# A Strassen feed-forward stage: first filter tap from ScalarE to VectorE, with another order of the DMA queue and of the opening

### What is the reference?

```python
def conv_ffn(h, w_in, conv_w, conv_b, w_out, pad):
    T = h.shape[1]
    u = h @ w_in
    up = jnp.concatenate([pad.astype(u.dtype), u], axis=1)
    c = conv_b + sum(up[:, j:j + T] * conv_w[j] for j in range(CONV_W))
    g, val = jnp.split(c, 2, axis=-1)
    y = (jax.nn.silu(g) * val) @ w_out
    return y, up[:, up.shape[1] - (CONV_W - 1):]
```

### Which lines change?

The first tap of the filter becomes a tensor_scalar (multiply, add) on VectorE, in front of the two that were there, in all 88 filtered tiles; ScalarE's `first_tap` goes. In SyncE's queue the store of a gated tile moves from ahead of the load of A22 to behind it, and in the opening behind the load of A12. In the opening, two of the four parts of the fourth combination are written straight into their places in `h_hi` and `h_lo` (once the direct products are done), and only two go through DRAM; GpSimd makes combination 3 behind the first difference and rest of weights of the first pair, not ahead of them; ScalarE and VectorE work through the opening in another order. The arithmetic is unchanged.

```diff
 F_ADDS = 6
+FOURTH = (3, 5, 7, 8)
 F_CHUNKS, F_JOBS = 4 + 4 * 5 + 2, 8 + 4 * 5 * 5 + 22
...
         ffr = place(U0 + 2192 + 2192, [P, T + 2])
-        t4_words = [(U0 + 4384, U0 + 4768), (S0 + 3072 + 1536 + 1152, S0 + 3072 + 1152), (U0 + 4384, U0 + 4768),
-                    (N0 + 2048 + 384, N0 + 2048)]
+        t4_words = [(S0 + 3072 + 1536 + 1152, S0 + 3072 + 1152), (U0 + 4384, U0 + 4768), (U0 + 5152, None), (N0 + 2048 + 384, None)]
         t4_raw = [place(low, [P, 384]) for low, high in t4_words]
-        t4_lo = [place(low, [P, 384], F32R) for low, high in t4_words]
-        t4_hi = [place(high, [P, 384], F32R) for low, high in t4_words]
+        t4_lo = [place(low, [P, 384], F32R) for low, high in t4_words[:2]] + [h_lo[:, k, 384:768] for k in (2, 3)]
+        t4_hi = [place(high, [P, 384], F32R) for low, high in t4_words[:2]] + [h_hi[:, k, 384:768] for k in (2, 3)]
         parts = [[hn[0], hn[1], hn[2], hn[3]], [hn[4], hn_late[0], hn_late[1], hn_late[2]]]
...
         ff_dram = nc.dram_tensor("ff_dram", [P, NFF, T], F32, kind="Internal").ap()
-        t4h_dram = nc.dram_tensor("t4_high_dram", [P, 4, 384], F32, kind="Internal").ap()
-        t4l_dram = nc.dram_tensor("t4_low_dram", [P, 4, 384], F32, kind="Internal").ap()
+        t4h_dram = nc.dram_tensor("t4_high_dram", [P, 2, 384], F32, kind="Internal").ap()
+        t4l_dram = nc.dram_tensor("t4_low_dram", [P, 2, 384], F32, kind="Internal").ap()
         oh_dram = nc.dram_tensor("out_high_dram", [P, KT, T], F32, kind="Internal").ap()
...
         comb_low, COMB_LOW = again(first_added, 9)
-        comb_stored = [again(consts_loaded, 96), again(rel_copied, 1), again(qkv_first[1], 16), again(qkv_first[2], 16)]
+        comb_stored = [again(consts_loaded, 96), again(rel_copied, 1)]
         t4_loaded, T4_LOADED = again(ident_loaded, 16)
...
         ff_stored, FF_STORED = again(rows_loaded, 16 * 13)
+        fourth_made, FOURTH_MADE = again(qkv_first[1], 16)
         blk_loaded, BLK_LOADED = dict(zip(("A11", "A12", "A21", "A22"), tok_loaded)), 16
...
                         columns_chunk(c0 + 2 * kt + half, 0, 0, w_ffn_in[l], P * kt + DFF * half)
-                for k in range(4):
+                def store_fourth(k):
+
                     sp.wait_ge(comb_low, COMB_LOW + 16 * l + 4 * k + 4)
...
                     sp.dma_start(t4l_dram[:, k, :], t4_lo[k].bitcast(F32)).then_inc(comb_stored[k][0], 16)
+
                 sp.wait_ge(chunk_done, c0 + 3)
...
                 load_block("A21", 0)
-                sp.wait_ge(comb_hn, COMB_HN + 8 * (l + 1))
+                store_fourth(0)
+                sp.wait_ge(comb_hn, COMB_HN + 8 * l + 7)
                 load_block("A22", 0)
-                store_tile(0)
+                store_fourth(1)
                 sp.wait_ge(gemm_done, g0 + 8)
...
                     sp.wait_ge(stored, before + 32 * (l + 1))
-                sp.dma_start(h_hi[:, 0:4, 384:768].bitcast(F32), t4h_dram).then_inc(t4_loaded, 16)
-                sp.dma_start(h_lo[:, 0:4, 384:768].bitcast(F32), t4l_dram).then_inc(t4_loaded, 16)
+                sp.dma_start(h_hi[:, 0:2, 384:768].bitcast(F32), t4h_dram).then_inc(t4_loaded, 16)
+                sp.dma_start(h_lo[:, 0:2, 384:768].bitcast(F32), t4l_dram).then_inc(t4_loaded, 16)
                 sp.wait_ge(chunk_done, c0 + 4)
                 load_block("A12", 0)
+                store_tile(0)
                 for n in range(PAIRS):
...
                         load_block("A21", n + 1)
-                        store_tile(n + 1)
                         sp.wait_ge(blk_done, BLK_DONE + done + 4)
                         load_block("A22", n + 1)
+                        store_tile(n + 1)
                         sp.wait_ge(blk_done, BLK_DONE + done + 7)
...
                         down_chunk(0, 0)
-                        store_tile(n + 1)
                         sp.wait_ge(blk_done, BLK_DONE + done + 4)
...
                         load_tiles(0)
+                        store_tile(n + 1)
                         sp.wait_ge(blk_done, BLK_DONE + done + 6)
...
                 if k == 3:
-                    stored, before = comb_stored[1]
+                    stored, before = comb_stored[0]
                     pool.wait_ge(stored, before + 32 * (l + 1))
...
                 block_rest("A11", 1)
+                if n == 0:
+                    combine(l, 3)
                 pool.wait_ge(blk_loaded["A22"], BLK_LOADED + 16 * (m + 1))
...
                     pool.wait_ge(blk_done, BLK_DONE + 8 * (m - 1) + 5)
+                else:
+                    pool.wait_ge(comb_made, COMB_MADE + 12 * (l + 1))
                 pool.tensor_tensor(S["S2"][2], S["A22"][2], S["S3"][2], ALU.subtract).then_inc(s_made, 1)
...
                 split(c0 + 3, ffn=l)
-                for k in range(1, 4):
-                    combine(l, k)
+                combine(l, 1)
+                combine(l, 2)
                 for n in range(PAIRS):
...
                         act.activation(t_hi[t][:, k, :], t_raw[t][:, k, :], ACT.Copy).then_inc(comb_high, 1)
-                    act.wait_ge(comb_hn, COMB_HN + 8 * l + (3, 5, 7, 8)[k])
-                    act.activation(t4_hi[k], t4_raw[k], ACT.Copy).then_inc(comb_high, 1)
-
-                def first_tap(unit, t, kind):
-
-                    n = t + NFF * kind
-                    act.wait_ge(pad_done, unit + 1)
-                    if t:
-                        act.wait_ge(ff_made, f0 + t)
-                    act.activation((cg, cv)[kind], ubuf[kind][:, 2:T + 4], ACT.Identity, scale=conv_c[l][:, n + 88:n + 89],
-                                   bias=conv_c[l][:, n + 132:n + 133]).then_inc(conv_step, 1)
+
+                def fourth_high(k):
+
+                    act.wait_ge(comb_hn, COMB_HN + 8 * l + FOURTH[k])
+                    if k >= 2:
+                        act.wait_ge(gemm_done, g0 + 8)
+                    act.activation(t4_hi[k], t4_raw[k], ACT.Copy).then_inc(fourth_made, 1)
...
                     else:
-                        stored, before = comb_stored[0]
+                        stored, before = comb_stored[1]
                         act.wait_ge(stored, before + 32 * (l + 1))
-                        stored, before = comb_stored[2]
-                        act.wait_ge(stored, before + 32 * (l + 1))
+                        act.wait_ge(comb_low, COMB_LOW + 16 * (l + 1))
                     act.activation(sig, cg, ACT.Sigmoid).then_inc(sig_done, 1)
...
                     if n == 0:
-                        stored, before = comb_stored[3]
-                        act.wait_ge(stored, before + 32 * (l + 1))
+                        act.wait_ge(comb_low, COMB_LOW + 16 * (l + 1))
                     act.wait_ge(part_done, PART_DONE + 2 * m + 1)
...
                     if n:
-                        first_tap(unit - 1, n + 1, 0)
                         first_copied(n)
...
                         made_high("S2", n + 1, 2)
-                        first_tap(unit, n + 2, 1)
                         made_high("S1", n + 1, 3)
...
                             tile_high(0, k)
-                        first_tap(unit, n + 2, 1)
                     act.wait_ge(part_done, PART_DONE + 2 * m + 2)
...
                 kept(1, 1)
-                act.wait_ge(chunk_done, c0 + 1)
                 weights_high(c0 + 2, 0)
                 kept(0, 2)
-                first_tap(u0, 0, 0)
                 weights_high(c0 + 3, 0)
+                kept(1, 2)
                 combined_high(0)
-                kept(1, 2)
+                fourth_high(0)
                 kept(2, 0)
-                first_tap(u0 + 1, 0, 1)
                 combined_high(1)
                 kept(2, 1)
+                fourth_high(1)
                 kept(2, 2)
                 combined_high(2)
-                kept(3, 0)
-                combined_high(3)
-                kept(3, 1)
                 loaded_high("A11", 0)
...
                 made_high("S3", 0, 1)
+                combined_high(3)
+                kept(3, 0)
+                loaded_high("A22", 0)
+                kept(3, 1)
+                fourth_high(2)
+                fourth_high(3)
+                made_high("S2", 0, 2)
+                kept(3, 2)
+                made_high("S1", 0, 3)
                 sigmoid(0, u0 + 1)
-                loaded_high("A22", 0)
-                kept(3, 2)
-                made_high("S2", 0, 2)
                 first_copied(0)
-                made_high("S1", 0, 3)
-                first_tap(u0 + 2, 1, 0)
                 loaded_high("A12", 0)
-                first_tap(u0 + 3, 1, 1)
                 made_high("S4", 0, 4)
...
                 weights_high(c0 + 5, 0)
-                first_tap(u0 + NU - 1, NFF - 1, 0)
                 sigmoid(NFF - 1, u0 + NU - 1)
...
                     dve.wait_ge(comb_made, COMB_MADE + 12 * l + 3 * k + 3)
-                    if k == 2:
-                        stored, before = comb_stored[0]
-                        dve.wait_ge(stored, before + 32 * (l + 1))
```

(40 more changed lines are left out.)

### Where does the old version spend its time?

One profiled execution on the slowest core, in us unless ns is written; L12 is line 12 of the kernel. 1 busy time (PEld: TensorE's weight loads), 2 busy tenths in 40 slices (PEclk: granted clock), 3 DMA queues, 4 the chain that ended last, 5 costly groups with the idle time before them and its releaser, 6 DMA issues. The chain is left out here.

```text
span 3321.2 us, 47554 instructions
## 1 busy us (share of the span) xinstructions
PE 3024.7 (91%) x18469; PEld 2905.4 (87%) x18469; DVE 2152.7 (65%) x3217; ACT 1317.2 (40%) x2678; POOL 1570.7 (47%) x975
## 2 busy tenths in 40 slices
PE   7999999896999998999987999999798889899998
PEld 6888888896999988999976888889798888899997
DVE  6666666256778877334776777754777878743475
ACT  4555555233333333112340666642333333311243
POOL 2222122225778774222334777752587778522231
PEclk8999999898999999999998999999899999999999
DMA  5222223212222224211104112321212222332111
GB/s 111 68 74 68 69 63 124 66 32 80 62 72 63 63 69 146 99 58 60 38 24 125 36 52 57 102 72 39 75 61 63 65 68 62 122 106 85 59 40 60
DMA packets 284366, 237.37 MB, mean 71 GB/s; under 512 B 29988, under 2 KB 266228, under 8 KB 284148
## 3 DMA queue, kind: packets, MB, share of 16 engines
q1 hardware_dynamic: 269336, 220.43, 22.5%
q10 hardware_dynamic: 14812, 13.97, 1.3%
HBM read 170.20 MB, written 64.16 MB: 71 GB/s over the span
## 5 line engine op out<-in xcount | busy, mean ns | idle before, releaser
L1152 PE MATMUL ps<-t,t 128*128 128x384 f32 (+1 forms) x4760 | 1614.1, 339 | 177.5 <-ACT t L2132 85.4
L1154 PE MATMUL ps<-t,t 128*128 128x384 f32 (+1 forms) x4760 | 1579.3, 332 | 0.0
L1153 PE MATMUL ps<-t,t 128*128 128x384 f32 (+1 forms) x4760 | 1578.8, 332 | 0.0
L1152 PEld LDWEIGHTS ps<-t,t 128*128 128x128 f32 x4760 | 914.5, 192 | 219.7 <-POOL t L938 116.6
L1153 PEld LDWEIGHTS ps<-t,t 128*128 128x128 f32 x4760 | 915.7, 192 | 1.0 <-issue 0.2
L1154 PEld LDWEIGHTS ps<-t,t 128*128 128x128 f32 x4760 | 914.2, 192 | 0.0
L938 POOL TENSOR_TENSOR t<-t,t 128x512 fp32r<-128x512 f32 x280 | 553.1, 1998 | 9.4
L894 POOL TENSOR_TENSOR t<-t,t 128x1024 fp32r<-128x1024 f32 x101 | 252.7, 2502 | 489.5 <-ACT t L1805 486.1
L2035 ACT ACTIVATE t<-t 128x512 fp32r<-128x512 f32 x320 | 193.7, 623 | 320.6 <-DMA t<-in_w_ffn_in 253.0
L2680 DVE SCALAR_TENSOR_TENSOR t<-t,t,t 128x1090 f32<-128x1090 f32 x88 | 178.9, 2033 | 199.7 <-ACT t L2031 195.2
L2742 DVE TENSOR_TENSOR t<-t,ps 128x384 f32<-128x384 f32 (+1 forms) x240 | 126.4, 531 | 279.6 <-PE ps L1154 279.6
(11 more groups left out here) (192 smaller groups left out, 4049.3 us busy)
## 6 DMA issues: line engine op xcount, KB each, us to landing
t<-in_w_ffn_in SPq DMA_DIRECT2D x160, 256.0 KB, 2.9
ff_dram<-t SPq DMA_DIRECT2D x44, 544.0 KB
t<-ff_dram SPq DMA_DIRECT2D x44, 544.0 KB, 6.4
t<-in_w_ffn_out SPq DMA_DIRECT2D x44, 512.0 KB, 3.5
t<-in_w_qkv_a SPq DMA_DIRECT2D x24, 512.0 KB, 4.0
t<-in_w_ple_gate SPq DMA_DIRECT2D x16, 512.0 KB, 3.9
out<-t SPq DMA_DIRECT2D x32, 192.0 KB, 2.1
t<-in_w_o_a SPq DMA_DIRECT2D x8, 512.0 KB, 4.1
```

The lines of the kernel that those rows point to most:

```text
L1152: pe.matmul(out, a_hi, b_hi, start=start, stop=False, skip_group_check=True)
L1153: pe.matmul(out, a_hi, b_lo, start=False, stop=False, skip_group_check=True)
L1154: return pe.matmul(out, a_lo, b_hi, start=False, stop=stop, skip_group_check=True)
```

### How fast was the old version?

| | us |
|---|---|
| time, median of 3 (3314.1 to 3318.29) | 3314.47 |
| the profiled execution's own time | 3322.99 |
| its span | 3321.2 |
| busy: TensorE matmul | 3024.7 |
| busy: VectorE | 2152.7 |
| busy: GpSimd | 1570.7 |
| busy: ScalarE | 1317.2 |

### What did the forecast say?

The prediction took a loop through the store, A22's load and ScalarE's tap to bound the pairs, and VectorE after the change: 3314.5 - 44 (pairs) - 12 (openings) = 3258 us, between 3205 and 3302.

### Faster or slower?

New time over old: 0.967, so faster.

The changed kernel takes 3205.81 us (median, 3204.33 to 3208.12), against 3314.5 us before: a ratio of 0.967 with a 95% interval of 0.9653 to 0.9687, or 109 us less. The profiled span falls from 3321.2 to 3204.1 us, by 117 us.

What follows compares the result with a forecast made beforehand.

Steps and rivals of the forecast that it cites:

- The limit: In the feed-forward pairs: a loop through the store, A22's load, ScalarE's first tap and VectorE sets the 24.8 us period.
- The load's own estimate: In the pairs: A22's load, put ahead of the store in SyncE's queue, leaves an estimated 5 us earlier.
- What the tap costs: In the pairs: two taps added to VectorE's work cost 1.2 to 1.8 us each, 3.0 us a pair.
- Contention with GpSimd: In the pairs: more of VectorE's work runs beside GpSimd, costing 0.5 us a pair.
- The sum: Over the kernel: 4.6 - 3.0 - 0.5 leaves 1.1 us a pair, 44 us in 40 pairs, plus 12 us from openings.
- the openings: Ahead of the two feed-forward stages: a gain of 6 us a layer, 12 us in all.
- The ceiling: In the pairs: at most TensorE's wait of 2.4 us a pair can be gained, 85 us in all.
- The way to the other side: Taps 2.6 us each, copies 0.7: 5.9 against 4.6 us saved; pairs lose 52, opening gives 12; 3354 us; slower 0.08.

### Why was the prediction right in its direction, and where its sum was off?

**The main cause.** The store of the gated tile stood in SyncE's queue ahead of the load of the weight block A22. SyncE takes its instructions in order, so a load whose place was free waited for VectorE to finish the tile. Lines of one pair of the kernel before (start us, duration us, engine, line, operation, idle before), around the store at 1011.88 us:

```profile
1008.90 0.37 ACT L2046 ACTIVATE t<-ps 128x256 f32<-128x256 f32 x1
...
1012.26 3.60 SPq L658 DMA_DIRECT2D t<-in_w_ffn_in  x2
...
1017.63 1.28 ACT L2031 ACTIVATE t<-t,t 128x1090 f32<-128x1090 f32 x1
...
1018.37 5.88 POOL L938 TENSOR_TENSOR t<-t,t 128x512 fp32r<-128x512 f32 x3
...
1019.33 0.47 ACT L2132 ACTIVATE t<-ps 128x384 f32<-128x384 f32 x1
1019.94 0.41 PE L1152 MATMUL ps<-t,t 128*128 128x384 f32 x1 [2.37 <-ACT t L2132]
```

The copy at 1008.90 us waits for the same signal of TensorE as the load of A22, so the load could have gone by then; it went at 1012.26, 0.38 us behind the store. Behind the load came GpSimd's sum S2 and ScalarE's high parts, and behind those in ScalarE's own order the first tap (1017.63), for which VectorE stood idle for 4.57 us, and the copy of bank 0 out of PSUM (1019.33), for which TensorE stood idle for 2.37 us; that bank holds the first 384 columns of the gate tile. From the tap on VectorE worked through to the next gated tile and its store at 1036.73 us; so the ring closed, at 24.8 us a pair. Moving that one store in the kernel before, in all pairs but the last of each layer, with all taps left on ScalarE and the old opening, took the kernel to 0.9643 of its time (0.9627 to 0.9659) and a pair to 21.67 us. The whole change gave 0.967. The tap, after which the change is named, is no part of the gain.

**The limit: right, but one way round the loop was missed.** The prediction said that TensorE does most of the work but a loop through the store, A22's load, ScalarE's first tap and VectorE sets the pair. The trace before bears it out: in the pairs of layer 0 VectorE waited 84.8 us, 19 times, for that tap, and 3.8 us for anything else, and the gate tile's copies (done at 1020.2 us) lay ready 3.5 us before VectorE took that tile up. What the prediction missed is that the copy of bank 0 hangs on the same late load. With the store left ahead of the load and the taps moved to VectorE, a pair took 24.8 us and the kernel 0.9948 of the time before, against 0.9957 with the taps on ScalarE: the loop closed through the copies instead, and taking out the tap gave nothing. With ScalarE's copies of the gate tile moved ahead of its high parts as well, a pair took 22.52 us and the kernel 0.9691, though the load was as late as before. So behind a late A22 moving the tap alone gave nothing, and the tap and the copies together gave most of the gain; the copies alone were not run. At the load, one move was enough. The load's own estimate, 5 us earlier, was near: from 0.38 us behind the store it went to 6.4 us ahead of it.

**What the tap costs: nearly right.** The prediction put 1.2 to 1.8 us on each tap, 3.0 us a pair. They measured 1.89 and 0.84 us, 2.7 us a pair. But it booked the removal of ScalarE's tap as part of what wins the idle time back. With the new queue and opening, and the taps of the pairs put back on ScalarE, the kernel takes 0.9562 of the time before, against 0.967 with them on VectorE: the move costs about 0.011 of the time, 36 us by these ratios and 31 us by the two profiled spans. The reason is that 2.7 us more work makes VectorE the limit (97.99 us busy in 100, TensorE waiting for it 39 times), while with the taps on ScalarE TensorE is busy throughout and VectorE, busy for 84% of the time, can wait 1.23 us for each tap.

**Contention with GpSimd: the wrong sign in the sum.** The prediction added 0.5 us a pair because more of VectorE's work would run beside GpSimd. VectorE is busy 314.74 us in 397 us of pairs before, 19.7 us a pair of 24.8, and 367.80 us in 376 after, 22.1 us a pair of 22.55. That is 2.4 us more, less than the 2.7 us of the taps, so the rest of its work costs 0.3 us less, not 0.5 more. The effect is real but goes both ways. The two later taps of all tiles fell from 371.8 to 311.1 us, 1.4 us a pair, since about half of them now run while GpSimd waits. The copies of two columns rose from 103.4 to 157.0 us, 1.2 us a pair: two of them in a row took 0.23 us alone and up to 1.34 us beside GpSimd. The prediction also misread its rows: it took 1.85 us as the two-input step's time undisturbed and 2.38 us as the time beside GpSimd, but the one of 1.85 us, at 1018.94, ran beside GpSimd's sums from 1018.37 on; undisturbed the step takes 1.35 us.

**The sum.** 4.57 us of idle time less 2.4 us of added work is 2.2 us a pair, against 2.26 and 2.5 measured; the prediction had 1.1. So the pairs gave 90.5 us and not 44. The other terms: the openings gave 10.6 us, against 12 forecast, and the way out of the last pairs gave 12 us that the prediction didn't have; the store there moves as well, and with the store put back in all pairs that stretch was 10.5 us longer again. The total of 109 us is twice the 56 forecast. That 3205.81 us still lies in the range, which began at 3205, is luck: the size of the gain in the pairs was missed by a factor of two.

**The ceiling was too low.** The prediction called TensorE's waits of 2.4 us a pair, 85 us in all, the most that could be had. The queue alone took the pairs from 24.8 and 25.0 to 21.67 us, 123.7 us in the 38 periods. The list of waits shows idle time only. These stretches (length, busy time and count of TensorE's matmuls, its weight loads, VectorE, ScalarE and GpSimd, granted clock, DMA share, GB/s) are of the kernel before and of the one with the new queue and opening and the taps of the pairs on ScalarE:

```profile
842.00:1239.00 397.00, 365.14 (x2133) 361.08 (x2132) 314.74 (x304) 155.02 (x273) 310.88 (x177) 0.97 0.22 66
```

```profile
820.00:1170.00 350.00, 350.00 (x2132) 350.00 (x2131) 293.71 (x306) 158.35 (x275) 290.75 (x178) 1.00 0.23 75
```

The same number of matmuls took 47 us less. Of these 31.9 us had been idle time; the other 15.1 us TensorE had been busy for longer, with a granted clock of 0.97 instead of 1.00. What lowers the clock is in the last section.

**The way to the other side didn't come.** It took 2.6 us for each tap beside GpSimd, and 0.7 us a pair for the small copies. No tap took over 1.95 us; the small copies did cost 1.2 us a pair, but the later taps gave it back. Had the queue not been changed too, only the opening's gain would have been left: taps on VectorE with the old queue measured 0.9948, taps on ScalarE with the old queue 0.9957, both with the new opening.

### What carries over to other kernels?

When an engine's idle time ends with an instruction of a second engine, look at what stands ahead of that instruction in the second engine's own order, and at every other instruction behind the same wait: several consumers may hang on it, and freeing only the one that the trace names can free nothing, as here. In a queue of DMA issues that is taken in order, put loads whose place is already free ahead of stores that wait for compute. When one change has several parts, run each alone: here one moved line gave at least as much as all of it, and another part cost a quarter of what could be won.

### What did the runs show of the hardware?

**Stalls of TensorE of about 2.9 us mostly cost more than their length.** Rows of the kernel before, in windows of 4 us (length, busy time and matmuls, granted clock, DMA share, GB/s), with TensorE's wait that ends at 971.21 us:

```profile
971.21 0.66 PE L1152 MATMUL ps<-t,t 128*128 128x384 f32 x1 [2.92 <-ACT t L2132]
```

```profile
964.00:968.00 4.00, 4.00 (x27) 1.00 0.74 223
968.00:972.00 4.00, 1.08 (x5) 0.80 0.15 44
972.00:976.00 4.00, 4.00 (x15) 0.50 0.00 0
976.00:980.00 4.00, 4.00 (x23) 0.85 0.15 45
980.00:984.00 4.00, 4.00 (x27) 1.00 0.30 76
...
1095.00:1099.00 4.00, 4.00 (x27) 1.00 0.02 4
```

After an idle time of 2.92 us the clock was granted at 0.50, that is 1.2 of 2.4 GHz, and four busy microseconds held 15 matmuls instead of 27. From 842 us to the end of layer 0's pairs TensorE waited 16 times for this copy. None of the eight waits of 0.96 to 2.37 us was followed by a lower clock. Of the eight of 2.86 to 3.02 us seven were followed by a clock of 0.50; the eighth, 2.99 us up to 1094.53, was not (the last row), and the runs do not show why. The windows behind the wait at 971.21 hold 15 and 23 matmuls where 27 and 27 fit, 16 matmuls or about 2.4 us lost beyond the idle time, and the list of waits shows none of that. In the Trainium skill, "TensorE: Matmul & The Clock Gate", section "What's actually happening", the gate's default is the lower rate and activity releases it; the rows agree, with 0.50 right behind the idle time and 1.00 again from 980 us on.

**VectorE beside GpSimd.** In the changed kernel the first tap took 0.84 us in a stretch in which GpSimd stood idle, and 1.89 us beside it, the later taps 1.35 and 2.27 us, two copies of two columns 0.23 and up to 1.34 us, while VectorE's additions out of PSUM took 0.55 us in all kernels. The Trainium skill, "SBUF — State Buffer", section "SBUF: two separate sides", has VectorE and GpSimd share a pair of ports that one of them holds for a whole instruction; the trace agrees as far as these operations on SBUF alone are drawn out by 0.9 to 1.1 us, less than one GpSimd instruction (1.27 us at its fastest), and those that read PSUM are not. One operation lost more: a later tap in the opening of the kernel before took 3.38 us. The tap, with one input in SBUF, took 0.84 us for 1090 columns where the two-input step took 1.35. In the Trainium skill, "VectorE: DVE Perf Modes", section "The perf-mode tier table (the rule you actually need)", float32 `tensor_scalar` in SBUF runs at twice the rate of `tensor_tensor`; the trace agrees in direction: a `tensor_tensor` of the same 1090 columns took 1.28 us at its fastest, 1.5 times the tap's time.
